# A transformer layer on eight cores: retention keys turned per half, memory rows prepared earlier, block merges moved last, x and residual tiles requested one by one

## The edit

- x tiles: SyncE asks for four; ScalarE asks for tile t + 3 when it comes to tile t. The first feed-forward's weights are asked for after given row factors. The reads of the residual before w_out go the same way, three tiles ahead, and the second feed-forward's weights are spread over the tiles.
- Retention: VectorE updates the state and scales the output of a step first and then does one half of the rotation of q or k, four times a unit, where it did a whole rotation before the first update and one before the second. ScalarE squares a step's output before it copies the state.
- Differential attention: at each pair VectorE copies the finished block and takes the filler's values before the sums and outputs of earlier blocks; the merge comes last.
- Memory: the rows are loaded, normalised and turned within the last pairs of differential attention. Scores follow the queries by three tiles instead of four (three query buffers), and the probabilities have two buffers instead of one.

```diff
...
@@ -260,13 +260,15 @@
         self.LAM = k.f32("AR", 22528, [128, 256])
         self.PR = k.f32("AR", 23552, [128, 2, 64])
 
+    def load(self, e, t):
+        k = self.k
+        e.dma_start(out=k.X[:, t, :], in_=k.dr["x"][t * 128:(t + 1) * 128, :]).then_inc(k.sem(f"c_x{t}"), 16)
+
     def sp(self, e):
         k = self.k
         for t in range(4):
-            e.dma_start(out=k.X[:, t, :], in_=k.dr["x"][t * 128:(t + 1) * 128, :]).then_inc(k.sem(f"c_x{t // 2}"), 16)
+            self.load(e, t)
         e.dma_start(out=k.gain, in_=k.dr["g_ffn1"]).then_inc(k.sem("n_gain0"), 16)
-        for t in range(4, NT):
-            e.dma_start(out=k.X[:, t, :], in_=k.dr["x"][t * 128:(t + 1) * 128, :]).then_inc(k.sem(f"c_x{t // 2}"), 16)
         e.dma_start(out=self.LAM, in_=k.dr["lam"]).then_inc(k.sem("c_lam"), 16)
         for dst, name in ((k.bgh[:], "bg"), (k.gdqk[:], "g_dqk"), (k.retinv[:], "ret_inv"), (k.rdec[:], "rdec"),
                           (k.ropeinv[:], "rope_inv")):
@@ -426,7 +428,8 @@
         parts = [(k.dr[tag + "_gu"][0], 4096), (k.dr[tag + "_dn"][0], 2048)]
         for g in range(5):
             parts += [(k.dr[tag + "_g4"][g], 4096), (k.dr[tag + "_u4"][g], 4096), (k.dr[tag + "_d4"][g], 4096)]
-        self.loads = Loads(k, parts, [n % 6 * SLOT_BYTES for n in range(17)])
+        order = (2, 0, 1, 5, 3, 4) if ni else (0, 1, 2, 3, 4, 5)
+        self.loads = Loads(k, parts, [order[n % 6] * SLOT_BYTES for n in range(17)])
         self.pieces = [(g, tb) for g in range(6) for tb in range(NB)]
         self.ubase = self.i * 88
         self.obase = self.i * 192
@@ -516,7 +519,9 @@
         self.after.square(e, self.pieces[p][1] * 4 + j)
 
     def square_x(self, e, t):
-        e.wait_ge(self.k.sem(f"c_x{t // 2}"), 32)
+        e.wait_ge(self.k.sem(f"c_x{t}"), 16)
+        if t > 0 and t + 3 < NT:
+            self.consts.load(e, t + 3)
         self.before.square(e, t)
 
     def act(self, e):
@@ -606,11 +611,10 @@
         if self.i == 0:
             e.wait_ge(k.sem("c_half"), 1)
             self.load(e, 0)
-            self.load(e, 1)
             for t in range(NT):
                 self.before.factor(e, t)
-                if t % 4 == 3:
-                    self.load(e, 2 + t // 4)
+                if t in (3, 7, 9, 11, 15):
+                    self.load(e, (3, 7, 9, 11, 15).index(t) + 1)
         for n in range(6, 17):
             self.load(e, n)
         if self.i == 0:
@@ -766,12 +770,12 @@
     def keep(self, e, v, ci):
 
         k, n = self.k, v * 4 + ci
+        e.wait_ge(k.sem("r_a"), n + 1)
+        e.activation(self.JK[n % 2], k.ps[4 + n % 2], AF.Square, accum_out=self.sss[:, ci:ci + 1]).then_inc(k.sem("r_q"), 1)
         if not (v % 4 == 3 and ci == 3):
             e.wait_ge(k.sem("r_st"), self.nstate(v, ci))
             e.activation(self.Sbf.rearrange("p c n -> p (c n)"), self.Sf, AF.Copy, scale=k.g512[v // 4] if ci == 3 else 1.0
                          ).then_inc(k.sem("r_sb"), 1)
-        e.wait_ge(k.sem("r_a"), n + 1)
-        e.activation(self.JK[n % 2], k.ps[4 + n % 2], AF.Square, accum_out=self.sss[:, ci:ci + 1]).then_inc(k.sem("r_q"), 1)
 
     def act(self, e):
         for u in range(16):
...
@@ -796,18 +800,17 @@
         dst = self.QT[u % 2] if i == 0 else self.KT
         if u == 0 and i == 0:
             e.wait_ge(k.sem("t_sin"), 8)
-        e.wait_ge(k.sem("r_e"), u * 12 + 2 * i + 2)
-        e.drain()
-        e.tensor_tensor(T[0], self.RAW[:, 2 * i, :], C, ALU.mult)
-        e.tensor_tensor(T[1], self.RAW[:, 2 * i + 1, :], Sn, ALU.mult)
-        e.tensor_tensor(T[2], self.RAW[:, 2 * i + 1, :], C, ALU.mult)
-        e.tensor_tensor(T[3], self.RAW[:, 2 * i, :], Sn, ALU.mult)
-        if i == 1 and u > 0:
-            e.wait_ge(k.sem(f"r_kt{(u - 1) % 2}"), 32 * ((u - 1) // 2 + 1))
-        e.drain()
-        e.tensor_tensor(dst[:, 0, :], T[0], T[1], ALU.subtract)
-        e.tensor_tensor(dst[:, 1, :], T[2], T[3], ALU.add)
-        e.drain().then_inc(k.sem("r_rope"), 1)
+        if part == 0:
+            e.wait_ge(k.sem("r_e"), u * 12 + 2 * i + 2)
+            if i == 1 and u > 0:
+                e.wait_ge(k.sem(f"r_kt{(u - 1) % 2}"), 32 * ((u - 1) // 2 + 1))
+        first, second = T[2 * part], T[2 * part + 1]
+        e.tensor_tensor(first, self.RAW[:, 2 * i + part, :], C, ALU.mult)
+        e.tensor_tensor(second, self.RAW[:, 2 * i + 1 - part, :], Sn, ALU.mult)
+        e.drain()
+        e.tensor_tensor(dst[:, part, :], first, second, ALU.add if part else ALU.subtract)
+        if part == 1:
+            e.drain().then_inc(k.sem("r_rope"), 1)
 
     def normed(self, e, v, ci):
         k, n = self.k, v * 4 + ci
@@ -837,15 +840,12 @@
         for u in range(16):
             if u > 0:
                 self.masked(e, u - 1)
-            self.rope(e, u, 0)
-            if u > 0:
-                self.update(e, u - 1, 0)
-                self.normed(e, u - 1, 0)
-            self.rope(e, u, 1)
-            if u > 0:
-                for ci in range(1, 4):
-                    self.update(e, u - 1, ci)
-                    self.normed(e, u - 1, ci)
+            for i in range(2):
+                for part in range(2):
+                    if u > 0:
+                        self.update(e, u - 1, 2 * i + part)
+                        self.normed(e, u - 1, 2 * i + part)
+                    self.rope(e, u, i, part)
 
     def factor(self, e, v, ci):
         k, n = self.k, v * 4 + ci
@@ -1252,9 +1252,11 @@
         e.wait_ge(k.sem("x_s"), 2 * I + a + 1)
         e.activation(P[:, :, c0:512], src[:, :, c0:512], AF.Exp, scale=0.125).then_inc(k.sem("x_e"), 1)
 
-    def act(self, e):
+    def act(self, e, mem):
         e.wait_ge(self.k.sem("o_m"), 32)
         for I in range(160):
+            if I == 126:
+                mem.act_rows(e)
             for a in range(2):
                 self.exp(e, I, a)
             f = self.filler(I - 1) if I > 0 else None
@@ -1350,24 +1352,26 @@
                                    ALU.mult, ALU.mult)
         e.drain().then_inc(k.sem("x_o"), 1)
 
-    def dve(self, e):
+    def dve(self, e, mem):
         self.dve_init(e)
         for I in range(160):
+            if I == 128:
+                mem.dve_rows(e)
+            f = self.filler(I)
+            if self.last(I):
+                self.copies(e, I)
+            if f and f[2]:
+                self.keep_v(e, f[0], f[1])
             if I >= 1 and self.last(I - 1):
                 self.sums(e, self.block(I - 1))
-            if I >= 2 and self.last(I - 2):
-                self.outs(e, self.block(I - 2))
-            if self.last(I):
-                self.copies(e, I)
-            f = self.filler(I)
-            if f and f[2]:
-                self.keep_v(e, f[0], f[1])
-            if self.last(I):
-                self.merged(e, I)
             if f and f[2]:
                 self.scaled(e, f[0], f[1])
             elif f:
                 self.summed(e, f[0], f[1])
+            if I >= 2 and self.last(I - 2):
+                self.outs(e, self.block(I - 2))
+            if self.last(I):
+                self.merged(e, I)
         self.sums(e, 31)
         self.outs(e, 31)
 
@@ -1416,8 +1420,8 @@
                 e.wait_ge(k.sem("d_pv"), 32)
                 self.loads.start(e, 6)
                 self.loads.start(e, 7)
-            if I == 120:
-                mem.prefetch(e)
+            if I == 127:
+                mem.pool_rows(e)
             if I >= 1 and self.last(I - 1):
                 self.norm_block(e, self.block(I - 1))
             if self.last(I):
@@ -1428,6 +1432,8 @@
                 self.factor(e, f[0], f[1])
             elif f:
                 self.turned(e, f[0], f[1])
+            if 121 <= I < 126:
+                mem.prefetch(e, I - 121)
         self.norm_block(e, 31)
 
     def turn(self, e, g, t):
@@ -1449,12 +1455,16 @@
 
     def sp(self, e, mem):
         for I in range(160):
+            if I == 120:
+                mem.sp_rows(e)
+            if I == 129:
+                mem.sp_turn_rows(e)
             if I >= 2 and self.last(I - 2):
                 self.turn_out(e, self.block(I - 2))
             f = self.filler(I)
             if f and f[2]:
                 self.turn(e, f[0], f[1])
-        mem.sp_rows(e)
+        mem.sp_gains(e)
         self.turn_out(e, 31)
 
 
...
@@ -1474,9 +1484,9 @@
         self.MKT = k.bf("AR", 4096, [128, 8, 256])
         self.VT = k.bf("AR", 8192, [128, 8, 256])
         self.QB = [k.bf("AR", 12288 + i * 2048, [128, 1024]) for i in range(2)]
-        self.MQT = [k.bf("AR", 16384 + i * 2048, [128, 8, 128]) for i in range(4)]
-        self.PF = k.f32("AR", 24576, [128, 1024])
-        self.PB = k.bf("AR", 28672, [128, 1024])
+        self.MQT = [k.bf("AR", 16384 + i * 2048, [128, 8, 128]) for i in range(3)]
+        self.PF = [k.f32("AR", (22528, 0)[i], [128, 1024]) for i in range(2)]
+        self.PB = [k.bf("AR", (28672, 26624)[i], [128, 1024]) for i in range(2)]
         self.VW = k.bf("W", 0, [128, 8, 1024])
```

(144 more changed lines are left out.)

6 lines of the change are left out of this document (removed).

## The program it belongs to

```python
x = x + 0.5 * swiglu(rms(x, ffn1_norm), ...)
h = rms(x, mix_norm)
rq, rk, rv, rg, dq, dk, dv, mq, gates = split(h @ w_in)
ro = rms(retention(rot(rq), rot(rk) * dk ** -0.5, rv)) * silu(rg)        # chunkwise recurrence, carried state
do = rms(diff_attention(rope(rms(dq)), rope(rms(dk)), dv, lam)) * 0.8     # chunk-causal, softmax - lam * softmax
mk, mv = split(rms(mem, mem_norm) @ mem_w_kv)
mo = softmax(rms(mq) @ rms(mk).T / 16) @ mv
g = sigmoid(gates + b_gate)
x = x + (g0 * (ro @ ret_w_o) + g1 * (do @ diff_w_o) + g2 * (mo @ mem_w_o)) @ w_out
x = x + 0.5 * swiglu(rms(x, ffn2_norm), ...)
y = rms(x, final_norm)
```

## Baseline

| | |
|---|---|
| median of 3 runs (lowest to highest) | 2711.12 us (2709.2 to 2967.86) |
| time of the profiled execution | 2707.84 us |
| its span, slowest core (all cores) | 2706.0 us (2689.9 to 2706.0) |
| granted TensorE clock, mean by core | 0.954 to 0.957 |
| busy: TensorE, VectorE, ScalarE, GpSimd | 2353.6 (87%), 1231.0, 864.7, 565.8 us |

### Profiler output for the unedited kernel

How to read it: one execution, slowest core, us unless ns; L and a number is a source line. 1 busy time by engine, 2 the same in 40 slices (tenths; PEclk the granted TensorE clock), 3 DMA queues, 4 the chain that set the end, 5 groups by cost and what they waited for, 6 DMA issues and landing times.

```text
span 2706.0 us, 38779 instructions; the slowest of 8 cores (2689.9 to 2706.0 us)
## 1 busy us (share of the span) xinstructions
PE 2353.6 (87%) x12848; PEld 1116.2 (41%) x12848; DVE 1231.0 (45%) x1974; ACT 864.7 (32%) x1524; POOL 565.8 (21%) x862
## 2 busy tenths in 40 slices
PE   0899999988888887999788888669699969999998
PEld 0344444433333333454444444444344424444443
DVE  1664334654444444243566666545212245433446
ACT  1211111333333334121566666656321121111113
POOL 1100000201010111143455555222134310000002
PEclk9999999999988888999899999889799999999999
DMA  9712333633232322322412111648421286112203
GB/s 219 118 20 28 47 47 55 165 53 57 36 57 38 55 36 36 54 42 38 63 25 50 25 25 27 91 84 127 62 33 28 55 183 97 29 19 47 47 1 125
DMA packets 281247, 165.34 MB, mean 61 GB/s; under 512 B 196448, under 2 KB 271584, under 8 KB 280928
## 3 DMA queue, kind: packets, MB, share of 16 engines
q0 software_dynamic: 76032, 76.55, 19.6%
q1 hardware_dynamic: 205024, 86.33, 14.9%
HBM read 175.42 MB, written 16.78 MB: 71 GB/s over the span
## 4 chain that ended last, share of the span: by engine, by line
PE 65%; DVE 10%; DMA 6%; DVEq 5%; issue 4%; ACT 3%; POOL 3%; SPq 2%; ACTq 0%; POOLq 0%
PE pp L461 11%; PE pp L469 11%; PE pp L486 11%; PE pp L697 6%; PE pp L1804 4%; PE pp L942 4%; PE pp L1167 3%; PE pp L693 2%; PE pp L1825 2%; PE pp L1823 2%; PE pp L926 2%; DMA sb_AR<-xs 2%; DMA sb_HT<-sb_AR 1%; PE pp L1510 1%; DMA sb_X<-sb_AR 1%
## 5 line engine op out<-in xcount | busy, mean ns | idle before, releaser
L461 PE MATMUL pp<-sb_HT,sb_W 128*128 128x512 bf16 x1408 | 336.3, 382 | 70.1 <-DMA sb_HT<-sb_AR 67.7
L512 ACT ACTIVATE sb_AR<-pp 128x512 f32<-128x512 f32 x176 | 105.2, 598 | 792.6 <-PE pp L461 792.5
L469 PE MATMUL pp<-sb_HT,sb_W 128*128 128x512 bf16 x1408 | 334.6, 381 | 0.2 <-DVE sb_X L1922 0.2
L486 PE MATMUL pp<-sb_W,sb_MT 128*128 128x512 bf16 x1408 | 315.8, 379 | 5.0 <-DVE sb_X L552 2.7
L546 DVE TENSOR_TENSOR sb_MT<-sb_AR,pp 128x512 bf16<-128x512 f32 x176 | 121.0, 687 | 407.4 <-PE pp L469 405.8
L552 DVE SCALAR_TENSOR_TENSOR sb_X<-pp,sb_X 128x512 f32<-128x512 f32 x384 | 259.3, 690 | 53.2 <-PE pp L486 52.9
L1253 ACT ACTIVATE sb_W<-pp 128x1024 bf16<-128x1024 f32 (+1 forms) x320 | 265.0, 906 | 40.6 <-PE pp L1196 24.2
L697 PE MATMUL pp<-sb_W,sb_HT 128*128 128x512 bf16 x1024 | 253.2, 405 | 0.0
L461 PEld LDWEIGHTS pp<-sb_HT,sb_W 128*128 128x128 bf16 x1408 | 138.1, 98 | 238.8 <-issue 75.1
L1167 PE MATMUL pp<-sb_W,sb_HT 128*128 128x512 bf16 (+1 forms) x1024 | 196.2, 339 | 32.9 <-DVE sb_X L1292 14.4
L486 PEld LDWEIGHTS pp<-sb_W,sb_MT 128*128 128x128 bf16 x1408 | 135.6, 98 | 177.6 <-issue 19.5
(11 more groups left out here) (170 smaller groups left out, 3072.8 us busy)
## 6 DMA issues: line engine op xcount, KB each, us to landing
sb_W<-out POOLq DMA_DIRECT2D x16, 768.0 KB, 8.1
sb_W<-ffn_g POOLq DMA_DIRECT2D x10, 1024.0 KB, 9.4
sb_W<-ffn_u POOLq DMA_DIRECT2D x10, 1024.0 KB, 13.4
sb_W<-ffn_d POOLq DMA_DIRECT2D x10, 1024.0 KB, 9.7
sb_X<-x SPq DMA_DIRECT2D x16, 512.0 KB, 19.6
xs<-sb_X SPq DMA_DIRECT2D x16, 512.0 KB, 3.8
sb_AR<-xs SPq DMA_DIRECT2D x16, 512.0 KB, 5.1
y<-sb_MT SPq DMA_DIRECT2D x16, 512.0 KB, 2.6
```

The source lines that it names most:

```text
L461: ins = e.matmul(ps[u % 2], wg[:, kk, c * 128:(c + 1) * 128], k.HT[:, kk, tb * 512:(tb + 1) * 512], start=kk == 0, stop=kk == 7)
L469: ins = e.matmul(ps[2 + u % 2], wu[:, kk, c * 128:(c + 1) * 128], k.HT[:, kk, tb * 512:(tb + 1) * 512], start=kk == 0, stop=kk == 7)
L486: ins = e.matmul(ps[4 + o % 4], self.AT[p % 2][:, c, j // 2 * 128:(j // 2 + 1) * 128], wd[:, c, j % 2 * 512:(j % 2 + 1) * 512], start=c == ...
L512: e.activation(self.SG[u % 3], k.ps[u % 2], AF.Silu).then_inc(k.sem("f_sg"), 1)
```

## On the chip

Run time went down by 6.3%.

The changed kernel takes 2540.21 us (median; 2539.79 to 2541.55) where the kernel before takes 2711.86: a ratio of 0.9371, 95% interval 0.9353 to 0.9389, or 172 us less. Some executions of every kernel take several per cent longer, with a lower granted clock on the cores of one die or both, and the ratios leave them out. The profiled execution has a span of 2540.0 us. From the page of the changed kernel: its span, TensorE's busy time, and the chain that ended last.

What follows compares the result with a forecast made beforehand. TensorE was taken as the bound, busy 2353.6 of 2706.0 us. Gains of 75 + 8 + 22 + 16 + 18 + 14 + 16 - 3 = 166 us gave 2545 us, 8 times in 10 between 2505 and 2605.

Steps and rivals of the forecast that it cites:

- its two terms: Retention: 75 us of the 97.0 us that steps wait for the bf16 state, and 8 us from the clock.
- The prediction's chain of update plus copy: Retention: 1.22 us of update and about as much for the copy fit under two projection groups, some 3.6 us.
- The 75 us forecast for TensorE's waits: Retention: with the state update first, 75 of the 97.0 us that steps wait for the bf16 state would go.
- the 8 us forecast for the clock: Retention: 8 us more from the clock, 0.90 to 0.93 there against 0.99 in the dense feed-forward.
- The start: 22 us forecast: First feed-forward: x tiles asked for one by one would save 22 of TensorE's 67.7 us wait for turned tiles.
- Differential attention: 16 us forecast: Differential attention: taking the values first would remove about half of the 32.9 us wait at L1167, 16 us.
- The 3 us charged for the memory rows: Differential attention: two row squares and scales move into pairs that ScalarE nearly fills, costing about 3 us.
- Memory attention: 32 us forecast: Memory attention: the double probability buffer would take 18 of 27.3 us, the earlier rows 14 of 16.9.
- Before w_out: 16 us forecast: Before w_out: residual tiles asked for three ahead would take 16 of the 24.1 us wait.
- The way it could have ended slower: Retention: late k rotation delays transposing DMAs; 12 us in each of 15 units, 180 us, about 2725 us; slower by over 2%: 0.01.

## Review

### Why the prediction's total was right and several of its terms were not

The forecast was 2545 us from a sum of 166 us; the change gave 172 us and 2540 us. The total is right partly by luck: terms that were too small and terms that were too large cancelled. In the two profiled spans, which differ by 166.0 us, retention gave 39 us more than its two terms and stages with no term 10 us, while the start, differential attention, memory attention and w_out together gave 49 us less than theirs.

**The main cause** is retention, where TensorE no longer stands for the bf16 copy of the state: VectorE updates the state before it rotates, and ScalarE squares a step's output before it copies the state. With only these two orders put into the kernel before, the time fell by 132 of the 172 us. In the traces of before and after TensorE's idle time in the stage fell from 90.3 to 6.7 us, and its busy time for the same matmuls from 442.3 to 403.9 us.

**Retention, the mechanism: half seen.** The prediction had VectorE's update behind a rotation as what held TensorE, and credited all of the gain to putting the update first. It said nothing of ScalarE's new order, square before state copy. The changed kernel with ScalarE's old order put back spent 534.9 us in retention, against 532.5 in the kernel before: VectorE's order without ScalarE's is worth nothing in this stage (it was not tried in the kernel before by itself). ScalarE's order alone, put into the kernel before, gave 57 us; both gave 132. The reason is VectorE's place in the middle: after an update it scales the step's output, and the factor for that comes from ScalarE's square through GpSimd. With the update first but the copy before the square, VectorE stood 3.10 us for the factor in the step read, and updates came 7.36 us apart; with the square first it stands 0.27 us and they come 4.53 us apart, which is TensorE's own pace of two projection groups and a step. With the old order on ScalarE the wait for the state copy still fell from 90.3 to 66.5 us, but the scores then waited 21.1 us for the end of the late rotation and turned keys cost 8.5 us, which took it back. The prediction's chain of update plus copy left the wait for the factor out, although it stands in the trace of the kernel before, 181.2 us of it in the stage. In the interval that ends with the step that TensorE waited 4.65 us for, VectorE first waits for the factor and only then rotates; its updates are 880.07 - 870.73 = 9.34 us apart:

```profile
870.73 1.22 DVE L833 SCALAR_TENSOR_TENSOR sb_AR<-sb_AR,pp 128x1024 f32<-128x1024 f32 x1 [0.31 <-issue]
...
875.05 0.75 DVE L817 SCALAR_TENSOR_TENSOR sb_MT<-pp,sb_small,sb_MT 128x512 bf16<-128x512 f32 x1 [3.10 <-POOL sb_small L859]
...
880.07 1.22 DVE L833 SCALAR_TENSOR_TENSOR sb_AR<-sb_AR,pp 128x1024 f32<-128x1024 f32 x1 [0.31 <-issue]
```

**Retention, the size: too small.** The 75 us forecast for TensorE's waits stand against 84 measured, and the 8 us forecast for the clock against 38. The rows of the kernel before show how a wait costs twice. Three stretches around that step (stretch, length, busy us and instructions of each engine, granted clock, DMA share, GB/s):

```profile
873.20:878.00 4.80, 4.69 (x21) 1.99 (x21) 2.86 (x5) 1.55 (x4) 0.82 (x2) 1.00 0.13 27
878.00:882.60 4.60, 0.01 (x1) 0.04 (x2) 2.90 (x4) 1.21 (x2) 0.00 (x0) 0.82 0.17 36
882.60:885.40 2.80, 2.80 (x7) 1.01 (x8) 0.91 (x2) 1.58 (x4) 0.81 (x2) 0.50 0.18 35
```

TensorE idles, and the work after it runs at a granted clock of 0.50, the 1.2 GHz level of 2.4 GHz. The 120 matmuls of the step that wait for the state copy took a mean of 436 ns before and 379 after, the projections beside them 405 and 380. The Trainium skill, TensorE: Matmul & The Clock Gate, Part 1, says that the array's clock is gated and that activity releases it; the trace agrees, as the clock of 0.50 follows the idle stretch. The step that failed is the size of the clock's term: the prediction read the mean clock of the stretch, 0.90 to 0.93 against 0.99, and took only a small part of what it says: 442.3 us of busy time at 0.90 against 0.99 would have said 40.

**The start: 22 us forecast, nothing measured on the slowest core.** The prediction saw that the first weight group still needs all of x over full DMA engines, and yet took 22 us. The first matmul came 16.9 us earlier, but retention started at 534.2 us before and at 534.5 after. With x asked for at once again in the changed kernel, the first matmul fell back to 62.66 us and retention still began at 534.48; both kernels had finished 116 matmuls at 100 us. The step that failed is that an earlier first matmul was counted as time saved: TensorE waited for the next turned tiles instead. Over the eight cores retention began at 531.7 to 534.8 us before and at 524.1 to 536.0 after, so some cores did gain. The traces point to the DMA engines' work on x and its transposes as the bound of the first 100 us; no run made that work smaller. The transposes weigh more than their bytes: in a slice of 10 us with mostly loads the changed kernel moved 246 GB/s at a DMA share of 1.09, in one with more transposes under way 128 GB/s at 1.36. The Trainium skill, DMA: Bandwidth & Descriptors, Latency and other measured facts, gives a transposing DMA an effective 261 GB/s where its middle dimension is not contiguous; the slice here is lower, but other transfers shared it, and no run timed a transpose by itself, so the figure is neither borne out nor contradicted.

**Differential attention: 16 us forecast, nothing measured.** The wait of the filler at its values did halve, from 32.9 to 17.1 us, as forecast. But the matmuls that read the values, which wait for VectorE's copy of a finished block, then waited 39.0 us instead of 26.3, the sum of these two rows of the kernel before:

```profile
L1218 PE MATMUL pp<-sb_X,sb_W 128*128 128x130 bf16 x1088 | 82.7, 228 | 19.7 <-DVE sb_X L1318 18.2 <-ACT sb_W L1253 0.9
L1218 PE MATMUL pp<-sb_AR,sb_W 128*128 128x130 bf16 x1088 | 81.0, 226 | 6.6 <-DVE sb_X L1318 5.7
```

With VectorE's old order in this stage put back the two waits summed to 56.7 us against 56.1, and the time was 2541.69 against 2540.21 us. The step that failed: a wait that ends at one line of an engine in step with others was counted as saved, when it was only reached later at the next line. The 3 us charged for the memory rows may be in the 1.6 us that the stage grew; they were not tested by themselves.

**Memory attention: 32 us forecast, 27.5 measured.** The exponentials' wait went from 27.3 to 13.9 us and that of the keys' projection from 16.9 to 3.7. What is left at the exponentials' place is new: 13.5 us for turned tiles (two waits, one of 9.0 us), where the prediction took the probability buffer as the only link. Only the traces show this; no run undid one of these changes alone.

**Before w_out: 16 us forecast, 8.5 measured.** VectorE in w_out, in the kernel before (L1922 adds the residual, L328 scales for the next norm):

```profile
L1922 DVE SCALAR_TENSOR_TENSOR sb_X<-pp,sb_AR 128x512 f32<-128x512 f32 x28 | 18.0, 686 | 45.3 <-DMA sb_AR<-xs 44.6 <-PE pp L1906 0.7
L328 DVE SCALAR_TENSOR_TENSOR sb_AR<-sb_X,sb_rs,sb_AR 128x1024 bf16<-128x1024 f32 x13 | 16.6, 1277 | 1.8 <-DMA sb_AR<-g_ffn 1.7
```

and after:

```profile
L1953 DVE SCALAR_TENSOR_TENSOR sb_X<-pp,sb_AR 128x512 f32<-128x512 f32 x32 | 20.8, 684 | 9.7 <-DMA sb_AR<-xs 6.4 <-PE pp L1935 3.3
L330 DVE SCALAR_TENSOR_TENSOR sb_AR<-sb_X,sb_rs,sb_AR 128x1024 bf16<-128x1024 f32 x14 | 17.9, 1281 | 28.5 <-DMA sb_HT<-sb_AR 27.2 <-POOL sb_rs L321 1.3
```

Residual tiles no longer hold VectorE (45.3 to 9.7 us), but the transposes do (1.8 to 28.5), and since VectorE's list is in order, TensorE waits behind it for another reason: 16.8 of the 24.1 us are left. The DMA share in the stage went from 0.83 to 1.03. This too is read from the traces alone, and the second feed-forward's weights, which moved in the same change, were not told apart from the residual tiles. On the eight cores the stage took 78.7 to 84.2 us before and 63.8 to 77.9 after, so most cores gained more than the slowest ones show.

**The way it could have ended slower** was the late rotation of k. TensorE did wait for turned keys, 6.7 us in three waits in the whole of retention and not 12 us in each unit. It was real where ScalarE had its old order: there the late rotation cost 21.1 us at the scores and 8.5 us for turned keys.

### What to carry to other kernels

Where an engine in the middle serves two chains in turn, here VectorE with the state and the output, follow every wait in its cycle and compare the cycle with the bottleneck's pace: an order on one engine can be worth nothing until that of another is changed too. Here VectorE's order alone took nothing off the stage, ScalarE's alone took 57 us off the time, and both took 132. A wait of TensorE inside dense matmuls can cost its length and then the slow matmuls behind it, 38 us on 84 here. Before crediting an earlier start or a wait moved off one line, ask what ends last behind it: at the start, later waits for turned tiles and a lower clock took back the 17 us, and in differential attention the next wait on the same engine took back the 16.
